# Page attention and the gated delta rule in one stage with one order of steps

**Trace summary.** One profiled execution on the slowest core, in us unless ns is written; L12 is line 12 of the kernel. 1 busy time (PEld: TensorE's weight loads), 2 busy tenths in 40 slices (PEclk: granted clock), 3 DMA queues, 4 the chain that ended last, 5 costly groups with the idle time before them and its releaser, 6 DMA issues. The chain is left out here.

```text
span 1353.0 us, 19391 instructions; the slowest of 8 cores (1323.6 to 1353.0 us)
## 1 busy us (share of the span) xinstructions
PE 1070.5 (79%) x7300; PEld 935.3 (69%) x7300; DVE 656.5 (49%) x1485; ACT 540.9 (40%) x1042; POOL 205.7 (15%) x230
## 2 busy tenths in 40 slices
PE   0999799969999993999994735638719998389997
PEld 0999799869889891566662422327718887389996
DVE  3884111323565445788893222232734543255673
ACT  4442110323445534676762212214324554244443
POOL 3441000021121100000003334320034300000000
PEclk9999899989999996899997778868869999699999
DMA  5442121530202104332004989714533430554540
GB/s 142 117 119 78 64 94 47 185 115 21 94 26 103 68 5 128 77 75 60 16 5 118 309 266 283 238 22 86 117 102 74 107 94 6 167 180 156 179 166 33
DMA packets 143206, 146.84 MB, mean 109 GB/s; under 512 B 50234, under 2 KB 117882, under 8 KB 141578
## 3 DMA queue, kind: packets, MB, share of 16 engines
q1 hardware_dynamic: 129226, 100.83, 27.1%
q0 software_dynamic: 9216, 33.56, 7.3%
q10 hardware_dynamic: 4672, 11.22, 2.2%
HBM read 120.49 MB, written 25.09 MB: 108 GB/s over the span
## 5 line engine op out<-in xcount | busy, mean ns | idle before, releaser
L273 PE MATMUL projg_acc<-xh,projg_w_hi 128*128 128x412 f32 (+2 forms) x352 | 124.1, 353 | 10.9 <-POOL projg_w_lo L307 10.9
L274 PE MATMUL projg_acc<-xl,projg_w_hi 128*128 128x412 f32 (+2 forms) x352 | 122.0, 347 | 0.0
L275 PE MATMUL projg_acc<-xh,projg_w_lo 128*128 128x412 f32 (+2 forms) x352 | 121.9, 346 | 0.0
L273 PE MATMUL proj_acc<-xh,proj_w_hi 128*128 128x412 f32 (+2 forms) x256 | 85.4, 334 | 11.8 <-DVE proj_w_lo L307 11.8
L766 PEld LDWEIGHTS pattn_out<-pattn_v,pattn_a 128*128 128x128 f32 x528 | 70.2, 194 | 33.6 <-issue 28.3
L1066 PE MATMUL sattn_zq<-sattn_kvp,sattn_qb 128*32 128x512 f32 (+2 forms) x168 | 29.2, 721 | 74.2 <-DMA sattn_kvp<-out_vb 53.6
L307 POOL TENSOR_TENSOR projg_w_lo<-projg_w_raw,projg_w_hi 128x1024 fp32r<-128x1024 f32 x12 | 37.9, 3160 | 324.4 <-ACT projg_w_hi L303 324.4
L275 PE MATMUL proj_acc<-xh,proj_w_lo 128*128 128x412 f32 (+2 forms) x256 | 85.1, 332 | 0.0
L274 PE MATMUL proj_acc<-xl,proj_w_hi 128*128 128x412 f32 (+2 forms) x256 | 85.0, 332 | 0.0
L237 PE MATMUL rows_acc<-rows_hi,xh 128*128 128x260 f32 x272 | 78.6, 289 | 0.4 <-DVE rows_lo L250 0.4
L273 PE MATMUL finish_acc<-finish_xn_hi,finish_w_hi 128*128 128x272 f32 x256 | 75.0, 293 | 4.9 <-DVE finish_xn_lo L2019 4.9
(11 more groups left out here) (312 smaller groups left out, 2698.2 us busy)
## 6 DMA issues: line engine op xcount, KB each, us to landing
finish_w_raw<-in_w_finish SPq DMA_DIRECT2D x48, 512.0 KB, 4.0
tmp_gdn_kv<-projg_y ACTq DMA_DIRECT2D x8, 1028.0 KB, 5.1
proj_w_raw<-in_w_proj SPq DMA_DIRECT2D x16, 512.0 KB, 4.7
gdn_kv<-tmp_gdn_kv SPq DMA_DIRECT2D x16, 512.0 KB, 4.2
rows_x<-in_x SPq DMA_DIRECT2D x15, 512.0 KB, 4.7
projg_w_raw<-in_w_gdn SPq DMA_DIRECT2D x12, 512.0 KB, 3.7
out_vb<-rows_out SPq DMA_DIRECT2D x16, 260.0 KB, 4.7
out_k<-proj_out SPq DMA_DIRECT2D x4, 1028.0 KB, 4.8
```

Source lines behind the costliest of these rows:

```text
L273: pe.matmul(out, w_hi(c), x_hi(c), start=(c == 0), stop=False)
L274: pe.matmul(out, w_hi(c), x_lo(c), start=False, stop=False)
L275: mm = pe.matmul(out, w_lo(c), x_hi(c), start=False, stop=(c == KC - 1))
```

**Old kernel.**

- median of the timed runs: 1357.64 us
- profiled execution: 1355.2 us, span 1353.0 us (slowest core; the cores span 1323.6 to 1353.0)
- TensorE busy: 1070.5 us (79%)
- VectorE / ScalarE / GpSimd busy: 656.5 / 540.9 / 205.7 us
- mean granted TensorE clock, this core: 0.910
- DMA queue of GpSimd (q0): 33.56 MB, 7.3% of 16 engines' span

**Computes.**

```python
def stick_breaking_attention(q, k, v, bias, q_offset):      # keys and values of the pages, then the new rows
    z = einsum('nqhd,nshd->nhqs', q, k) * scale + bias
    log_1m = where(mask, log_sigmoid(-z), 0.0)
    log_rest = cumsum(log_1m, axis=3, reverse=True) - log_1m # a sum over all later keys
    a = where(mask, exp(log_sigmoid(z) + log_rest), 0.0)
    return einsum('nhqs,nshd->nqhd', a, v)

def gated_delta_rule(q, k, v, g, beta, state):              # in chunks of c tokens
    decay = exp(where(causal, g_cum[:, None] - g_cum[None, :], -inf))
    m = where(strict, (k * beta) @ k.T * decay, 0.0)
    t_inv = triangular_solve(m + eye, eye)
    u = t_inv @ (v * beta)
    w = t_inv @ (k * beta * exp(g_cum))
    qk = where(causal, q @ k.T * decay, 0.0)
    for each chunk:                                          # the recurrence
        v_new = u - w @ s
        o = (q * exp(g_cum)) @ s + qk @ v_new
        s = s * exp(g_last) + (k * exp(g_last - g_cum)).T @ v_new
```

**Change tried.**

`page_attention` and `gdn` become `delta_and_pages`. The page groups are cut into four steps each (`p_score`, `p_carry`, `p_turn`, `p_apply`) and put into the list `STEPS`: one after each chunk's scores from the third on, one after each column of the solve, and the rest evenly over the recurrence. VectorE's solve and scores, which it did ahead of the list, are now steps of it. PSUM is split into five banks for the delta rule (`A`, `B`, `O`, `R0`, `R1`, before eight) and three for the pages (before six; the scores `z` had two buffers and now have one, as have the tiles `pt`, `psp`, `acc` and `pa`). There are three page slots in place of five, and all page and block loads are issued by GpSimd, with its half of the solve between the later of them. Some SBUF tiles of the delta rule now share memory.

```diff
-def gdn(nc, name, kv_dram, q_dram, vb_dram, win_dram, rate_dram, out_w_dram, consts, same_block_dram, state_dram, mix,
-        new_state, states_stored):
+def delta_and_pages(nc, name, kv_dram, q_dram, vb_dram, win_dram, rate_dram, out_w_dram, consts, same_block_dram, state_dram,
+                    mix, new_state, states_stored, k_dram, bias_rows_dram, pages_dram, page_rows_dram, pool_dram):
...
+    GROUPS = page_groups()
+    NPG = len(GROUPS)
+    NBUF = 3
+    seq_of = [s for s, _ in GROUPS]
+    size = [len(pages) for _, pages in GROUPS]
+    firsts = [seq_of.index(s) for s in range(2)]
+    landed = [16 * sum((1 if kind == "pool" else 2) for y in range(x % NBUF, x + 1, NBUF) for kind, _ in GROUPS[y][1])
+              for x in range(NPG)]
+    page_steps = []
+    for x in range(NPG + 1):
+        page_steps += [("p_score", x)] if x < NPG else []
+        page_steps += [("p_carry", x - 1)] if x else []
+        page_steps += [("p_turn", x)] if x < NPG else []
+        page_steps += [("p_apply", x - 1)]
+    EARLY, AHEAD = GROUP + 3, 2
+    SOLVE_AFTER = 10
     STEPS = [("decay", ORDER[0])]
-    for i, j in enumerate(ORDER):
-        STEPS += [("decay", x) for x in ORDER[i + 1:i + 2]]
-        STEPS += [("out_decay", j)] if has_out(j) else []
-        STEPS += [("scores", j)]
+    def score_steps(i):
+        j = ORDER[i]
+        return ([("decay", t) for t in ORDER[i + 1:i + 2]] + ([("out_decay", j)] if has_out(j) else []) + [("scores", j)])
+    for i in range(EARLY):
+        STEPS += score_steps(i)
+        if i >= AHEAD:
+            STEPS.append(page_steps.pop(0))
+    STEPS.append(("solve_new", 0))
+    for c in range(BLK - 1):
+        STEPS.append(("solve", c))
+        if c % 4 == 3 and EARLY + c // 4 < ALL:
+            STEPS += score_steps(EARLY + c // 4)
+        STEPS.append(page_steps.pop(0))
     STEPS += [("turn_k", SAMPLE), ("turn_v", SAMPLE)]
+    rest = []
     for i, j in enumerate(ORDER):
         now = lambda step: [(step, t) for t in ORDER[i + 1:i + 2]]
-        STEPS += now("turn_k") + [("old0", j)] + now("half32") + [("old1", j), ("v_new0", j)] + now("join32")
-        STEPS += [("v_new1", j)] + now("turn_v") + [("update0", j)] + now("half64") + [("update1", j)] + now("join64")
-        STEPS += [("norm_out", j), ("turn_out", j)] if has_out(j) else []
+        rest += [("old0", j)] + ([("join64", j)] if i else []) + [("old1", j)] + now("turn_k") + [("v_new0", j)] + now("half32")
+        rest += [("v_new1", j)] + now("turn_v") + now("join32") + [("update0", j), ("update1", j)] + now("half64")
+        rest += [("norm_out", j), ("turn_out", j)] if has_out(j) else []
+    npages = len(page_steps)
+    for n, step in enumerate(rest):
+        STEPS.append(step)
+        while page_steps and (npages - len(page_steps)) * len(rest) < (n + 1) * npages:
+            STEPS.append(page_steps.pop(0))
     def count(*steps):
         own = [x for x in STEPS if x[0] in steps]
         return {x: n + 1 for n, x in enumerate(own)}
-    R = ("old0", "old1", "v_new0", "v_new1", "update0", "update1")
-    at_pe = count("decay", "out_decay", "scores", "turn_k", "turn_v", "half32", "join32", "half64", "join64", "turn_out", *R)
+    REC = ("old0", "old1", "v_new0", "v_new1", "update0", "update1")
+    at_pe = count("decay", "out_decay", "scores", "turn_k", "turn_v", "half32", "join32", "half64", "join64", "turn_out", *REC)
     at_act = count("decay", "out_decay", "turn_k", "turn_v", "half64", "v_new0", "v_new1", "norm_out")
     at_dve = count("scores", "half32", "join32", "join64", "old0", "old1", "update0", "update1", "turn_out")
...
+        gate, v_new = key[:, 0:4], key[:, 4]
         kv = st.sb("kv", [P, 5, 2 * H, P])
         m = mat("m", ALL)
-        q, gate, o, qk = (mat(s, 4) for s in ("q", "gate", "o", "qk"))
+        q, qk = (mat(s, 4) for s in ("q", "qk"))
...
-        dec = mat("dec")
-        eg, dec_t = st.sb("eg", [P, H, P]), st.sb("dec_t", [P, H, P])
+        dec = kd = mat("dec")
+        eg_dec_t = vb = mat("eg_dec_t")
+        eg, dec_t = eg_dec_t[:, 0], eg_dec_t[:, 1]
         blk, x = (st.sb(s, [P, NGROUP, BLK, BLK]) for s in ("blk", "x"))
-        part, part_1 = (st.sb(s, [P, BLK, BLK]) for s in ("part", "part_1"))
+        part, part_1 = (st.sb(s, [P, HALF // 4 * HALF // 4]) for s in ("part", "part_1"))
...
-        e, v_new, on = (st.sb(s, [P, H, P]) for s in ("e", "v_new", "on"))
-        vb, kd = mat("vb"), mat("kd")
+        e, on = (st.sb(s, [P, H, P]) for s in ("e", "on"))
         state = st.sb("state", [P, 2, H, P])
-        A, B0, B1, C = (st.psum(s, [P, H, P]) for s in ("A", "B0", "B1", "C"))
-        L, M = ([st.psum(f"{s}{n}", [P, H, P]) for n in range(2)] for s in "LM")
+        A, B, O = (st.psum(s, [P, H, P]) for s in ("A", "B", "O"))
+        R = [st.psum(f"R{n}", [P, H, P]) for n in range(2)]
+        kvp = st.sb("kvp", [P, NBUF, GP, NC * PAGE + SBW])
+        kp, vp = kvp[:, :, :, 0:NC * PAGE], kvp[:, :, :, NC * PAGE:]
...
+        pt, psp, acc = (st.sb(s, [P, GP, HQ]) for s in ("pt", "psp", "acc"))
+        pa = st.sb("pa", [P, GP, NC, 2 * C2])
...
+        zq = st.psum("zq", [P, 512])
+        z = st.psum("z", [P, GP, NC, 2 * C2])
+        pout = st.psum("pout", [P, 2, 2 * P])
...
         @block.gpsimd
         def _(pool):
-            for s in (key[:, 4], kv[:, 4], q[:], gate[:]):
+            pool.memset(kvp[:, 0, 0], 0.0)
+            pool.drain()
+            def load_pages(x):
+                b = x % NBUF
+                if x >= NBUF:
+                    pool.wait_ge(used, x - NBUF + 1)
+                for p, (kind, n) in enumerate(GROUPS[x][1]):
+                    at = slice(n * P, (n + 1) * P)
+                    if kind == "pool":
+                        pool.indirect_dma_start(kvp[:, b, p], None, pool_dram,
+                                                bass.IndirectOffsetOnAxis(ap=index[:, n:n + 1], axis=0)).then_inc(page_in[b], 16)
+                    elif kind == "new":
+                        pool.dma_start(kp[:, b, p].rearrange("d (c k) -> d c k", c=NC)[:, :, 0:TS], by_chunk(k_dram[:, SEQ:])
+                                       ).then_inc(page_in[b], 16)
+                        pool.dma_start(vp[0:TS, b, p], vb_dram[SEQ:, 0:SBW]).then_inc(page_in[b], 16)
+                    else:
+                        pool.dma_start(kp[:, b, p].rearrange("d (c k) -> d c k", c=NC), by_chunk(k_dram[:, at])
+                                       ).then_inc(page_in[b], 16)
+                        pool.dma_start(vp[:, b, p], vb_dram[at, 0:SBW]).then_inc(page_in[b], 16)
+            load_pages(0)
+            pool.wait_ge(indexed, 1)
+            load_pages(1)
...
                     rest = BLK - 1 - c
-                    t, inv, low = part_1[:, 0:c + 1, 0:rest], x[:, 1], blk[:, 1]
+                    t = part_1[:, 0:(c + 1) * rest].rearrange("p (c i) -> p c i", i=rest)
+                    inv, low = x[:, 1], blk[:, 1]
                     pool.tensor_tensor(t, inv[:, 0:c + 1, c:c + 1].to_broadcast([P, c + 1, rest]),
                                        low[:, c + 1:BLK, c].rearrange("p (a i) -> p a i", a=1).to_broadcast([P, c + 1, rest]),
                                        ALU.mult)
                 del left[:n]
             pool.wait_ge(const_set, 1)
-            pool.wait_ge(block_in[1], 16)
-            solve_on(11)
-            for j in range(NCH - 3):
-                pool.wait_ge(pe_step, at_pe["v_new1", j])
-                pool.memset(y[0:HALF, j % 3, :, HALF:HALF + BLK], 0.0).then_inc(cleared, 1)
-                solve_on(5)
+            for n in range(3, NPG):
+                load_pages(n)
+                if n == SOLVE_AFTER:
+                    pool.wait_ge(block_in[1], 16)
+                if n >= SOLVE_AFTER:
+                    solve_on(8)
         @block.tensor
         def _(pe):
...
             act = lambda s, j: pe.wait_ge(act_step, at_act[s, j])
+            def page(step, x):
+                if step == "p_score":
+                    pe.wait_ge(page_in[x % NBUF], landed[x])
+                    if x:
+                        pe.wait_ge(biased, x)
+                    else:
+                        pe.wait_ge(ready, 1)
+                    keys_of = kp[:, x % NBUF, 0:size[x]].rearrange("d p (c k) -> d p c k", c=NC)
+                    for c in range(NC):
+                        mm = pe.matmul(zq[c * 32:(c + 1) * 32, 0:size[x] * PAGE].rearrange("r (p k) -> r p k", k=PAGE),
+                                       qb[:, seq_of[x], c], keys_of[:, :, c], start=True, stop=True)
+                    mm.then_inc(p_scores, 1)
+                elif step == "p_turn":
+                    pe.wait_ge(biased, x + 1)
+                    if x:
+                        pe.wait_ge(weights, x)
+                    for p in range(size[x]):
+                        mm = pe.matmul(z[:, p].rearrange("k c r -> k (c r)"), zb[:, p * PAGE:(p + 1) * PAGE], ident[:],
```

(232 more changed lines are left out.)

316 lines of the change are left out of this document (57 added, 259 removed).

**Predicted.** Transfers were taken to bound most of the page stage and TensorE the recurrence. Start 25, scores 60, solve 62 to 66, storing and reloading 15 and recurrence 189 gave about 353 us against some 435, so 1280 us, range 1240 to 1325.

**Outcome.** Run time went down by 3.3%.

The changed kernel took 1307.82 us (median of 4 runs, 1305.42 to 1313.18), the kernel before 1357.64 us (1352.3 to 1363.17 in three runs) in the same comparison. In some runs the cores of one die or both work at a lower granted clock and take some per cent longer, whatever the kernel, and such runs are left out of the medians and ratios here. The ratio is 0.967, with a 95% interval from 0.964 to 0.971. It is faster, by less than forecast: the gain is some 45 us by the ratio and 50 us by the medians, where 80 were expected. The time lies in the stated range of 1240 to 1325 us.

What follows compares the result with a forecast made beforehand.

Steps and rivals of the forecast that it cites:

- page steps and page transfers fit into the idle time: Joint stage: removing one stage boundary and filling idle time of the scores and solve was to save 80 us.
- transfers bound most of it: Old page stage, 172.3 us: page transfers were taken to set most of its pace, at 8.2 us per group.
- start and scores, with the first page steps: Opening of the joint stage: start 25 us as before, scores 60 us, from some 50 before plus nine page steps.
- column solve with page groups between: Solve: eight groups of four columns, each with a page group at 8.2 us; 62 to 66 us instead of some 50.
- storing and reloading the solution: Joint stage, between solve and recurrence: storing the solution and loading it again was put at 15 us.
- recurrence with the other page groups: Recurrence: 138 us, plus 36 for some eleven page groups, plus 15 for waits on shared banks, 189 us.
- The base, the recurrence before: Recurrence: its old time, bound by TensorE from 1022 to about 1160 us, was put at 138 us.
- The shared banks: Recurrence: waits on delta-rule banks shared by steps that had their own were put at 15 us.
- The page steps' engine work: Recurrence: some eleven page groups at 4.2 us each, 3.3 at full clock, were put at 36 us.
- The forecast's parts of the old delta rule: Old times used in the sum: start 25, scores some 50, solve some 50, storing and reloading 15, recurrence 138 us.
- expected the clock to rise: Joint stage: the clock of 0.74 to 0.76 should rise with fewer TensorE pauses; small gain, inside the estimate.
- The way to a slower kernel: Joint stage: in-order page steps wait out latencies, page loads delay solution loads; stage 455 us, kernel 1375; slower by over 2%: 0.07.

**Why the gain came, and why it was 45 us and not 80.**

**The main cause: page work fills the delta rule's idle time.** With the same joint stage, banks, buffers and queues, but the page steps in one piece behind the delta rule (and GpSimd's half of the solve ahead of its later loads), the kernel took 1378.0 us; with the page steps spread over scores, solve and recurrence it took 1307.8 us. The spreading is worth 70 us. On the slowest cores the page piece of 175.1 us disappears, and the delta rule becomes longer by 8.4 us (start and scores), 35.2 us (column solve), 3.6 us (reload) and 65.5 us (recurrence). The step of the forecast by which page steps and page transfers fit into the idle time was right in kind; what they cost there was more than it said.

**A gain that the forecast did not name: the queue.** In the kernel before, with only the loads of blocks and new rows moved from SyncE's queue to GpSimd's, the page stage fell from 172.3 to 150.0 us and the kernel from 1351.5 to 1331.2 us (ratio 0.983, 0.977 to 0.990). In the old kernel the block group that was needed next waited beside the pages of later groups; one wait of TensorE for it lasted 16.9 us. The forecast had read those waits as plain limits of the transfers ("transfers bound most of it"), at 8.2 us per group, but the same bytes went through in 150 us. The DMA engines were busy for about 131 us of the stage both times; what went was their idle time. The Trainium skill states in "DMA: Bandwidth & Descriptors", section "Queues, rings and completion order", that each DMA engine takes turns between the queues that have work for it, packet by packet. The trace agrees in so far as both queues moved data between 792 and 808 us (3.60 MB on GpSimd's, 1.29 MB on SyncE's); the single turns aren't shown. The Trainium skill also warns in "SBUF — State Buffer", section "🔬 SBUF: two separate sides", that the descriptors of loads from GpSimd's queue can't be written while VectorE, in an operation that uses two ports, holds the pair that both share, and advises the other queues. Here the move to GpSimd's queue paid 20 us all the same. That the order of arrival is the reason fits the timeline, but no run changed the order within one queue. Nor was the joint stage run with its blocks on SyncE's queue, so how much of the 20 us is in the changed kernel's gain is open.

**The costs of joining.** The kernel with the pages last is 47 us slower than the old kernel with all its page and block loads on GpSimd's queue (1378.0 against 1331.2 us), though both do the same work one part after the other. On the slowest cores 25 us of it are the page piece (175.1 against 150.0 us, with three slots and single buffers), and against the old kernel's own trace 8.6 us are start and scores, 2.6 us the column solve and 5.2 us the recurrence. So one way to split the gain is 20 (queue) - 47 (joining) + 70 (spreading) = 43 us, rounded. The three add up to the gain by construction, and as they come from two comparisons, in which the kernel before took 1357.6 and 1351.5 us, each is uncertain by some 6 us.

**The sum, term by term** (forecast against the slowest core of the changed kernel):

| term | forecast | measured |
|---|---|---|
| start and scores, with the first page steps | 85 | 75.7 |
| column solve with page groups between | 64 | 76.0 |
| storing and reloading the solution | 15 | 22.3 |
| recurrence with the other page groups | 189 | 216.2 |
| joint stage | 353 | 390.2 |

(The trace is of the longest of the four runs. Over the medians of its eight cores the joint stage takes 376 us, and the recurrence 202.3 us.)

The term that was most wrong is the recurrence's, with 27 of the 37 us. It had three parts and a base. The base, the recurrence before, was put at 138 us and is 145.5 us. The shared banks were put at 15 us; they and the recurrence's new order of steps cost 5.2 us: without any page steps the recurrence takes 150.7 us. The page steps' engine work was put at 36 us and costs 34.7 us: with only six groups loaded and all steps kept, the recurrence takes 185.4 us. The third part was left at nothing: the page transfers' effect on the recurrence. With all loads it takes 216.2 us, 30.8 us more. (Over the medians of the eight cores the three are 6.7, 36.7 and 15.2 us; the slowest core sets the time.) In the whole kernel those 15 groups' transfers cost 39 us, 1307.8 against 1268.5 us. The forecast had let transfers set the pace only in the solve, and there their price is the smaller part: 76.0 us with them, 66.3 us without, of which the solve alone is 40.8 us and the page steps between its columns 25.5 us. A third price, 9.7 us, lies on the reload of the solution: 22.3 us with the page loads, 12.6 us without.

**Where errors cancelled.** The forecast's parts of the old delta rule (25, 50, 50, 15 and 138 us) add up to 278 us, but that stretch, from 898 to 1160 us, has 262 us: storing and reloading the solution were already in the first 124 us. What the forecast added to it for the joining was 75 us (10, 14, 36 and 15), and the delta rule grew by 128.3 us. The column solve shows it best: 14 us were to be added to "some 50" and 37.8 us were added to 38.2. So the solve's growth was mis-sized as well, and too large a base, the cheap banks and the queue's gain hid part of that. That the time fell inside the stated range is in part luck.

**How transfers cost time in a stretch that TensorE bounds.** TensorE seldom waits for a page there: on the slowest core once, 2.3 us. Its busy time in the recurrence grows from 170.7 to 185.8 us for the same 1712 matmuls while the granted clock falls from 0.97 to 0.90 of 2.4 GHz, the mean of stretches at its two levels, and its pauses grow by 15.7 us. Of these, 8.5 us are four pauses in which VectorE and ScalarE rest too, described in the last section. The two halves hang together. Stretches of the slowest core's recurrence:

```profile
core 1: us, PE busy (x) PEld busy (x) DVE busy (x) ACT busy (x) POOL busy (x), PEclk, DMA share, GB/s
1008.30:1012.20 3.90, 1.33 (x14) 1.05 (x14) 1.46 (x5) 0.73 (x2) 0.00 (x0) 1.00 0.97 333
1012.20:1015.60 3.40, 3.40 (x15) 2.57 (x16) 0.61 (x2) 0.98 (x3) 0.00 (x0) 0.50 0.07 23
1027.00:1029.30 2.30, 0.03 (x1) 0.00 (x0) 0.00 (x0) 0.00 (x0) 0.12 (x1) 0.99 0.91 324
1029.30:1036.10 6.80, 6.17 (x27) 5.47 (x27) 1.38 (x5) 3.65 (x12) 0.00 (x0) 0.50 0.61 177
1036.10:1061.70 25.60, 25.38 (x275) 21.33 (x274) 12.93 (x45) 10.65 (x33) 5.80 (x8) 1.00 0.42 116
```

Behind a pause of TensorE of 2.6 us (from 1008.3 us) the clock stands at its lower level for 3.4 us, behind one of 2.9 us (from 1027.0 us) for 6.8 us, and in the next 25.6 us, with hardly a pause, it stays at 1.00. Over the recurrence the lower level costs (1 - 0.90) x 216.2 = 22 us, where without the later loads it costs (1 - 0.97) x 185.4 = 6 us; the difference of 16 us is about the 15.1 us of longer TensorE work. So pauses were paid a second time, in clock. The forecast expected the clock to rise because TensorE would pause less; in the recurrence it was 0.96 before and 0.90 after. Loads of an eighth of the bytes, without the blocks, gave back 23 of the 39 us (1284.5 us); the other 16 us come with the indirect loads that are left, by their number, their small transfers or their issue. What exactly makes the pauses is open.

**The way to a slower kernel** that was named, 10 us of added latency for each of 21 groups and page loads that delay the small loads of the solution, did not come in its first part: the page steps cost about 35 us in the recurrence for eleven groups, the price of their work. The second part did come, at 9.7 us.

**What to carry to other kernels.**

Here joining two stages paid by the interleaving alone. Price the joined kernel with its work unmixed first: here that was 47 us slower than the same two stages with the same queue, and the interleaving had to win it back. When pieces for one consumer are loaded from two queues, try them in one queue in the order of need before anything bigger is changed; here that alone took 20 us off the old kernel. Count how many groups ahead a load can start from the order of the steps, not from the number of slots. When transfers are moved under a stretch that TensorE bounds, don't take them as free: here they added 31 us to a recurrence of 185 us, half of it as a lower clock behind short pauses. And check that the parts into which a forecast splits the old time add up to it.

**What the runs showed that was not expected.**

With three slots in place of five the old order of page steps took 274 us in place of 150 us, and TensorE's granted clock in that stage fell from 0.78 to 0.69.

In the changed kernel's recurrence there are pauses in which TensorE, VectorE and ScalarE all rest, four of 1.2 to 2.9 us on the slowest core (8.5 us in all), each ended by a VectorE operation whose matmul had long ended. (A fifth, of 2.3 us, ends with a page landing.) One of them in the timeline (start, us, instruction; merged rows):

```profile
1005.26 1.00 PE L1472 MATMUL gdn_A<-gdn_r,gdn_yt 128*128 128x64 f32 x8
...
1007.02 0.94 POOL L1297 DMA_INDIRECT gdn_kvp<-in_pool,gdn_index  x1 [0.27 <-issue]
...
1007.19 1.16 PE L1359 MATMUL gdn_R<-gdn_key,gdn_dec 128*128 128x128 f32 x8
...
1010.34 0.42 DVE L1781 TENSOR_TENSOR gdn_y<-gdn_A,gdn_y 128x256 f32<-128x256 f32 x1 [5.47 <-remote]
...
1010.91 0.60 PE L1477 MATMUL gdn_B<-consts,gdn_y 128*64 128x128 f32 x4 [2.57 <-DVE gdn_y L1781]
```

The matmuls that VectorE's sum needs end at 1006.3 us, GpSimd's last page issue of that group ends at 1008.0 us, and the sum starts at 1010.3 us. ScalarE starts again 0.1 us behind VectorE, and the DMA engines are busy for 0.97 of the time from 1008.3 to 1012.2 us. The cores differ: one more has three such pauses of over 1 us (5.2 us in all), while on the other six, 11 of the 13 pauses of all three engines over 0.9 us, of up to 4.2 us, end with a page landing. With only six groups loaded no core has in the recurrence a pause of all three engines of over 0.5 us, nor has one with the page steps last. With indirect loads of an eighth of the bytes and no blocks, three of 0.9 to 1.4 us, 3.5 us in all, stand on the slowest core, one to three on each other core of its die, and none on the other die; VectorE or ScalarE ends them. That they come with the page loads is shown; whether by GpSimd's issuing, by the transfers or by something that the trace doesn't record is open.
